# Band attention's query tiles projected between its steps, and rotary copies multiplied in place

## What was changed

Only the key tile and query tile 0 are projected ahead of the attention. Query tile f+1 is projected in the attention, after the transposes and values of the step that follows the first step with tile f; ACT's copies stand behind that step's exponentials, DVE's rotation behind the bounds of the next step's scores. The value tile is projected after the scores of step 0. ACT's copy for the rotation goes straight to the tile that DVE multiplies in place; the buffers `R4` (attention) and `R1` (retention) are gone.

```diff
+def next_query(us, i):
+    f = us[2 * i - 2][0] + 1 if 1 <= i <= len(us) // 2 and us[2 * i - 2][1] == 0 else 0
+    return f if f < HA // 2 else 0
...
-            queries_a()
+            for f in KEY_FIRST[:2]:
+                query_a(f)
             attend_a()
...
# TensorE, in attend_a
-                        if i == 1:
+                        if i == 0:
                             values_a()
...
                             fill(("Y", "A", l, j), calls)
+                        if next_query(us, i):
+                            query_a(next_query(us, i))
...
# ScalarE
-                    for i, f in enumerate(KEY_FIRST):
-                        if i >= 2:
-                            ahead(("qa", l, KEY_FIRST[i - 1], xc[-1]))
-                            act.wait_ge(qk_ready, (HB + len(KEY_FIRST)) * l + HB + i - 1)
...
-                        act.activation(R4[:, i % 2, :], b[:, :], ACT.Copy).then_inc(act_step, k.inc(act_step))
...
+                def query_a(f):
+                    i = KEY_FIRST.index(f)
+                    key = ("qa", l, f, "x")
+                    dst = qA[:, f, :] if f < 4 else kA[:, 0, :]
+                    act.wait_ge(filled, filled_at(key))
+                    if i < 2:
+                        act.wait_ge(dve_read, dve_at(("br", 1, l, 6 + i, xc[-1])))
+                    else:
+                        act.wait_ge(qk_ready, (HB + len(KEY_FIRST)) * l + HB + i - 1)
+                    b, turn = bank[plan.by_key[key].bank], SG[:, i % 2, 0:T]
+                    act.activation(dst[:, 0:T], b[:, :], ACT.Copy).then_inc(act_step, k.inc(act_step))
...
# ScalarE, in attend_a
                         for u in (2 * i, 2 * i + 1) if i < n else ():
                             softmax_row("A", us, u)
-                        if i == 1:
+                        if i == 0:
                             for c in xc:
                                 out_of(("va", l, c), ...)
+                        if i == 1:
                             rows_out("A", us, 0)
...
+                        if next_query(us, i):
+                            query_a(next_query(us, i))
...
# VectorE
-                        v.tensor_tensor(dst[:, 0:T], R4[:, i % 2, :], cosA, ALU.mult)\
...
+                    v.tensor_tensor(dst[:, 0:T], dst[:, 0:T], cosA, ALU.mult).then_inc(dve_step, k.inc(dve_step))
...
# VectorE, in attend_a, behind the bounds of step i
+                        if i and next_query(us, i - 1):
+                            query_a(next_query(us, i - 1))
...
# retention, first block: ScalarE, then VectorE
-                act.activation(R1[:, f % 2, :], b[:, :], ACT.Copy, scale=by).then_inc(act_step, k.inc(act_step))
+                dst = qT[:, f, :] if f < 4 else kT[:, f - 4, :]
+                act.activation(dst, b[:, :], ACT.Copy, scale=by).then_inc(act_step, k.inc(act_step))
...
-                v.tensor_tensor(dst, R1[:, f % 2, :], cosR, ALU.mult).then_inc(dve_step, k.inc(dve_step))
+                v.tensor_tensor(dst, dst, cosR, ALU.mult).then_inc(dve_step, k.inc(dve_step))
```

More of the change, by code:

```diff
@@ L308, in make_plan @@
         p.limit += QL - 1 + l
[L310 to L315, removed]
+        def query_a(f):
+            p.chunk(("qa", l, f), ("qa", l, f))
+            p.job(("qa", l, f, "x"), "A", [] if upd else [("qa", l, f)])
+            if upd:
+                p.job(("qa", l, f, "c"), "A", [("qa", l, f)])
         def values_a():
@@ L654, in build @@
         yT1 = place("yT1", F0 + 12288, 8, T)
-        R1, G1 = place("R1", F0 + 16384, 3, T), place("G1", F0 + 17920, 2, T)
+        G1 = place("G1", F0 + 17920, 2, T)
         unread, stats = place("unread", F0 + 16384, D), place("stats", F0 + 17408, TX, 2, 6)
@@ L712, in build @@
         Cr, Cs = place("Cr", B0 + 8192, KD, C), place("Cs", B0 + 10240, KD, C)
-        R4 = place("R4", B0, 3, T)
         LAT, KR = place("LAT", B0 + 1536, QL + KVL, A), place("KR", B0 + 5376, 1, A)
@@ L1333, in _, with query_a @@
                     linear(("va", l, "c"), ("vac", l), H2["c"], own_cols("c"))
[L1335 to L1338, removed]
+                def query_a(f):
+                    for c in xc:
+                        linear(("qa", l, f, c), ("qa", l, f), H2[c], own_cols(c))
                 def values_a():
@@ L1912, in _ @@
                     shift_x(l, j)
-                def queries_a():
-                    for i, f in enumerate(KEY_FIRST):
-                        if i >= 2:
-                            ahead(("qa", l, KEY_FIRST[i - 1], xc[-1]))
-                            act.wait_ge(qk_ready, (HB + len(KEY_FIRST)) * l + HB + i - 1)
[L1919 to L1924, removed]
-                        act.activation(R4[:, i % 2, :], b[:, :], ACT.Copy).then_inc(act_step, k.inc(act_step))
[L1926 to L1932, removed]
@@ new lines, in query_a @@
+                def query_a(f):
+                    i = KEY_FIRST.index(f)
[8 more added lines that the diff above has]
+                    act.activation(dst[:, 0:T], b[:, :], ACT.Copy).then_inc(act_step, k.inc(act_step))
+                    for at in (0, 64):
+                        act.activation(turn[at:at + 32, :], b[at + 32:at + 64, :], ACT.Copy)\
+                            .then_inc(act_step, k.inc(act_step))
+                    act.activation(turn[96:P, :], b[64:96, :], ACT.Copy).then_inc(act_step, k.inc(act_step))
+                    out_of(key, turn[32:64, :], slice(0, T), rows=32)
+                    if upd:
+                        out_of(("qa", l, f, "c"), dst[:, T:A], slice(0, C))
@@ L2774, in _, with query_a @@
                             .then_inc(res_ready, k.inc(res_ready))
[L2776 to L2780, removed]
-                        v.tensor_tensor(dst[:, 0:T], R4[:, i % 2, :], cosA, ALU.mult)\
[L2782 to L2785, removed]
+                def query_a(f):
+                    dst = qA[:, f, :] if f < 4 else kA[:, 0, :]
+                    tmp = SG[:, KEY_FIRST.index(f) % 2, 0:T]
+                    dve.wait_ge(act_read, act_at(("qa", l, f, "x")))
+                    v.tensor_tensor(dst[:, 0:T], dst[:, 0:T], cosA, ALU.mult).then_inc(dve_step, k.inc(dve_step))
+                    v.tensor_tensor(tmp, tmp, sinA, ALU.mult).then_inc(dve_step, k.inc(dve_step))
+                    dve.wait_ge(*k.own())
+                    v.tensor_tensor(dst[:, 0:T], dst[:, 0:T], tmp, ALU.add).then_inc(qk_ready, k.inc(qk_ready))
                 def attend_a():
```

## What the kernel has to compute

```python
(qa_x, ka_x, va_x, za_x, ...) = in_proj(hx, w_in)      # 8 query heads, 2 key heads of 64
qa, ka = apply_rope(qa_x, cos_a, sin_a), apply_rope(ka_x, cos_a, sin_a)
# blocks of 128 queries; keys of the block and its two neighbours, plus all 256 context keys
s_loc = einsum("bnqhgd,bnkhd->bnhgqk", qb, kw) * SCALE_A     # masked to |i - j| <= 128
s_ctx = einsum("bnqhgd,blhd->bnhgql", qb, k_ctx) * SCALE_A
p = softmax(concatenate([s_loc, s_ctx, s_sink], -1))
o = p_loc @ vw + p_ctx @ v_ctx
# layer 0 only (update_ctx): the context's own queries attend to the context keys too
```

## The kernel as it stood

| | before |
|---|---|
| time, median of 3 (lowest to highest) | 3373.33 us (3371.47 to 3377.61) |
| the profiled execution's own time | 3374.43 us |
| its span in the profile | 3372.7 us |
| PE busy | 3334.9 us, 99% |
| DVE busy | 2129.5 us, 63% |
| ACT busy | 1483.3 us, 44% |
| chain that ended last, by engine | PE 92%, DVE 3%, ACT 2%, issue 1%, DMA 1% |

### Its profile

The page is one execution under the profiler, slowest core; times in us unless marked ns, Lnnn a source line. Parts: engine busy times, 40 slices in busy tenths (PEclk is TensorE's granted clock), DMA queues, the critical chain, the costliest instruction groups (busy, mean ns, idle before and its releaser), DMA issues.

```text
span 3372.7 us, 50924 instructions
## 1 busy us (share of the span) xinstructions
PE 3334.9 (99%) x19621; PEld 2927.9 (87%) x19621; DVE 2129.5 (63%) x4041; ACT 1483.3 (44%) x2611; POOL 665.6 (20%) x549
## 2 busy tenths in 40 slices
PE   8999999999999999999999999999999999999999
PEld 6778887999999999999998678878888876777888
DVE  6577876899896668898885443353333655445444
ACT  5242334356767653333333552372212556446223
POOL 0000000037778943465450000000000000000000
PEclk9999999999999999999999999999999999999999
DMA  7544553379989999999993111102112321221223
GB/s 300 195 157 162 203 192 124 122 239 294 302 283 331 303 308 374 361 373 385 386 382 115 38 45 63 57 14 63 63 64 69 138 87 39 76 82 45 94 96 104
DMA packets 233280, 600.95 MB, mean 178 GB/s; under 512 B 20688, under 2 KB 104016, under 8 KB 230096
## 3 DMA queue, kind: packets, MB, share of 16 engines
q1 hardware_dynamic: 174384, 418.57, 35.9%
q0 software_dynamic: 36864, 134.23, 11.5%
q10 hardware_dynamic: 21792, 44.88, 3.6%
HBM read 537.84 MB, written 59.77 MB: 177 GB/s over the span
## 4 chain that ended last, share of the span: by engine, by line
PE 92%; DVE 3%; ACT 2%; issue 1%; DMA 1%; DVEq 0%; ACTq 0%
PE bank L958 62%; PE bank L1262 16%; PE bank L1231 3%; PE bank L1361 2%; PE bank L1066 2%; PE bank L1445 1%; PE bank L997 1%; PE bank L1041 1%; PE bank L1398 1%; DMA WR<-in_weights 1%; PE bank L1145 1%; DVE WL L2178 1%; ACT WH L1580 1%; ACT PTB L1612 0%; PE bank L1219 0%
## 5 line engine op out<-in xcount | busy, mean ns | idle before, releaser
L2178 DVE TENSOR_TENSOR WL<-WR,WH 128x1024 fp32r<-128x1024 f32 x522 | 639.6, 1227 | 505.8 <-ACT WH L1580 467.7
L1580 ACT ACTIVATE WH<-WR 128x1024 fp32r<-128x1024 f32 x522 | 551.1, 1060 | 658.5 <-PE bank L1262 315.2
L958 PE MATMUL bank<-Hh,WH 128*128 128x384 f32 (+1 forms) x1440 | 514.1, 357 | 1.6 <-DVE WL L2178 1.6
L958 PE MATMUL bank<-Hh,WL 128*128 128x384 f32 (+1 forms) x1440 | 504.4, 350 | 0.0
L958 PE MATMUL bank<-Hl,WH 128*128 128x384 f32 (+1 forms) x1440 | 504.3, 350 | 0.0
L958 PE MATMUL bank<-Hxh,WH 128*128 128x512 f32 x992 | 390.4, 394 | 2.5 <-DVE firsts L2805 2.5
L958 PE MATMUL bank<-Hxh,WL 128*128 128x512 f32 x992 | 387.5, 391 | 0.0
L958 PE MATMUL bank<-Hxl,WH 128*128 128x512 f32 x992 | 386.9, 390 | 0.0
L1262 PE MATMUL bank<-ah,WH 128*128 128x384 f32 x1024 | 342.1, 334 | 3.0 <-DVE WL L2178 3.0
L1262 PE MATMUL bank<-al,WH 128*128 128x384 f32 x1024 | 342.1, 334 | 0.0
L1262 PE MATMUL bank<-ah,WL 128*128 128x384 f32 x1024 | 342.1, 334 | 0.0
(11 more groups left out here) (432 smaller groups left out, 6210.1 us busy)
## 6 DMA issues: line engine op xcount, KB each, us to landing
WR<-in_weights SPq DMA_DIRECT2D x492, 512.0 KB, 3.9
WR<-in_vrows SPq DMA_DIRECT2D x128, 512.0 KB, 8.5
gelu_by_expert<-geU ACTq DMA_DIRECT2D x128, 192.0 KB, 4.6
gates_by_expert<-tab SPq DMA_DIRECT2D x24, 1024.0 KB, 8.2
geV<-gelu_by_expert SPq DMA_DIRECT2D x128, 192.0 KB, 6.7
Gt<-gates_by_expert SPq DMA_DIRECT2D x84, 256.0 KB, 7.4
wvec<-in_wvec SPq DMA_DIRECT2D x8, 1024.0 KB, 18.5
x_kept<-X ACTq DMA_DIRECT2D x1, 3072.0 KB, 10.7
```

The lines of the kernel that those rows point to most:

```text
L958: yield nc.tensor.matmul(b[0:rows, out_cols], a, r, start=n == 0, stop=n == len(pairs) - 1)
L1580: act.activation(WH[:, n % SLOTS, :, :].rearrange("p a b -> p (a b)"), WR[:, c % SLOTS, :, :].rearrange("p a b -> p (a b)"), ACT.Copy)\
L2178: v.tensor_tensor(WL[:, n % SLOTS, :, :].rearrange("p a b -> p (a b)"), WR[:, plan.splits[n] % SLOTS, :, :].rearrange("p a b -> p (a b)"), ...
```

## Timing with the edit

Run time stayed within half a per cent, up by 0.27%.

The changed kernel takes 3382.54 us (median; 3379.62 to 3388.12) against 3374.08 us for the kernel before in the same comparison: +8.5 us, ratio 1.0027 with a 95% interval of 1.002 to 1.0035. It is slower, by a quarter of a per cent. The profiled execution took 3387.68 us (span 3385.9), at the long end of those times, so its span is not set against the span before; waits and clocks of the stages are.

What follows compares the result with a forecast made beforehand. PE was taken to bound the kernel where the change acts; 1.6 + 2.2 + 3, about +7 us on 3373.3 us, gave a forecast of 3380 us, range 3373 to 3387 us.

Steps and rivals of the forecast that it cites:

- The direction and the cause: Start of the attention: first scores wait for query tile 0's rotation, 5.1 us, formerly covered by three projections; slower, chance 0.47.
- No gain from the new place: Steady attention steps: PE is busy for the whole 20 us window, so projecting three query tiles there fills no idle time.
- Layer 0's start: Layer 0, first scores: context part covers about 2.8 us of the rotation; PE idles 2.3 us against 0.7, +1.6 us.
- Layer 1's start: Layer 1, first scores: nothing covers the rotation; 5.1 us idle against 2.85, the 1.8 us clock loss again; +2.2 us.
- The later tiles of layer 1: Layer 1, between steps: 3.05 us of ACT copies precede transposes' copies and exponentials; PE waits about 1 us thrice, +3 us.
- The sum: Whole kernel: 1.6 + 2.2 + 3, about +7 us on 3373.3 us.
- The other side: Layer 1: earlier value projection removes old waits with low clock (4.6 us), ACT's slack takes copies; about 3372 us; faster 0.12.
- The buffers that are gone: Rotary copies in attention and retention: the copies that lose their buffers keep their sizes.

## Afterwards

### Why the prediction was right

**The direction and the cause.** The main cause is that TensorE (PE) now waits for the rotation of query tile 0 before the first scores: 2.3 us in layer 0 and 5.2 us in layer 1, where the kernel before waited 0.7 and 2.9 us. Three later projections used to run in that time. With the value projection moved ahead of those scores, and everything else of the change kept, the kernel took 3376.8 us instead of 3382.5: 5.7 of the surplus of 8.5 us went, all of it in layer 1 by the trace, since in layer 0 a wait for the bank of the value tile took the place. With query tile 1 projected ahead again as well, it took 3375.6 us, which cannot be told from the kernel before. The smaller part of the surplus does come from the projections that stayed between the steps, as told below.

**No gain from the new place.** The prediction held that the projections fill no idle time between the steps, since PE was busy throughout a steady window there. The profile after agrees: the matmuls are the same in number, and the 30 us window from 3040 us, in which PE had been busy for 30.00 us, has 28.61 us of work.

**Layer 0's start, forecast at +1.6 us.** The wait came as said: 2.3 us against 0.7 us. What the sum left out is the clock behind it. PE's granted clock had been 1.00 in this window and was 0.96 after, that is 40 x 0.04 = 1.6 us more. This is the largest term that was missing, and it is as large as the rise of the wait. The sum had no term for it; in the kernel before, the 0.7 us wait had left the clock of layer 0 at 1.00.

**Layer 1's start, forecast at +2.2 us.** The wait was 5.2 us against 2.9 us before, +2.3 us. The clock's loss did come again in the same size: 30 x 0.06 = 1.8 us before, 30 x 0.02 + 30 x 0.04 = 1.8 us after. The Trainium skill, page "TensorE: Matmul & The Clock Gate", section "What's actually happening", says that the array's default clock is the low one and that activity releases it. The trace agrees as far as it goes: the eight first score matmuls took 2.0 us behind the 5.2 us wait, at a granted clock of 0.50, against 1.06 us in a steady step.

**The later tiles of layer 1, forecast at +3 us.** PE waited 0.7 us at each, 2.2 us in all, at the place foreseen, but for another reason than the one given. The prediction had PE wait for exponentials that stand behind ACT's copies. The row of waits names ACT's last copy of the query tile itself: PE's jobs take eight PSUM banks in turn, the last transposes of the next step are the eighth job behind the tile and want its bank, and ACT empties that 3.1 us after it is filled. Counted from start to start, layer 1's transposes took 20.3 us against 17.1 us before, so these held banks cost about 3.2 us, more than the idle time that the view of waits counts. The forecast's 1 us for each was an estimate without a working, and that it fits is in part luck. Each projection between the steps also took about 0.2 us longer than one in a row of projections (5.63 against 5.44 us, from its first matmul to the next step's scores), some 1.2 us for the six, which was not forecast.

**The sum.** Waits and clock at either end, and the two stretches around the attention with the same matmuls in each kernel, in us, from the profiled executions; the last column is the measured time of the kernel:

| kernel | PE's waits in the two attentions | lost to the clock | sum | against before | the two stretches | against before | time measured against before |
|---|---|---|---|---|---|---|---|
| before | 3.6 | 1.8 | 5.4 | | 302.0 | | |
| changed | 9.7 | 3.4 | 13.1 | +7.7 | 311.7 | +9.7 | +8.5 |
| changed, value projection ahead of the first scores | 6.5 | 1.6 | 8.1 | +2.7 | 307.0 | +5.0 | +2.8 |
| changed, tile 1 projected ahead too | 4.5 | 0.0 | 4.5 | -0.9 | 304.3 | +2.3 | +1.6 |
| before, with the in-place copies alone | 3.6 | 1.8 | 5.4 | 0.0 | 301.9 | -0.1 | -1.5 |

The measured differences have 95% intervals, in the table's order, of 6.7 to 11.8, 0.7 to 6.7, -1.0 to 5.1 and -3.7 to 2.4 us, and each stretch's difference lies within them. Waits and clock alone fall short of the stretches by 2 to 3 us where projections stand between the steps. For the changed kernel what was said above closes that gap: 1.6 + 1.6 us at layer 0's start, 2.3 us at layer 1's, 3.2 us for the held banks and 1.2 us for the six projections are 9.9 us, against 9.7 us timed. So the uncovered rotation and the clock behind it are 5.5 us of it, and the place between the steps 4.4 us. That the 4.4 us would vanish with another place or with more banks was not tried; it is read from the trace. The forecast of +7 us had the three terms that it named right within 0.2 us and missed 2.8 us: the clock in layer 0 and the 0.2 us per projection.

**The other side, which did not come.** The strongest case against the forecast was that the earlier value projection would remove layer 1's old waits, 2.9 us and their low clock. Those waits did go, but the wait for the rotation stands ahead of the value projection and took their place with more.

**The buffers that are gone.** Multiplying in place instead of from a separate buffer, alone, gave 3372.5 us against 3374.0 us, ratio 0.9989 to 1.0007: no difference that can be measured.

### What to carry to other kernels

When work is taken from in front of a stage, ask first which latency it covered: here three projections were hiding a 5.1 us chain through two other engines, and the place they were moved to had no idle time to give. To hide such a chain, one block of work as long as the chain was enough here (5.4 us for 5.1), but look also at the ring of buffers: a tile that its reader empties late stops the job that is a whole ring behind it. Behind a new wait of 2.3 us on TensorE the lower clock cost another 1.6 us, and behind one of 2.0 us nothing, so carry the clock's loss as a chance wherever a new wait appears, not only where one was seen before. And time a stretch with the same matmuls at either end: idle time and the clock's loss together came out 2 to 3 us short of what such a stretch lost.

### What was not expected of the hardware

Waits of nearly the same length did not bring the same clock. With the value projection moved ahead, a wait of 2.3 us in layer 0 went with a mean granted clock of 0.96 over 40 us, and one of 2.0 us in layer 1 left it at 1.00; with tile 1 ahead too, 3.7 us of idle time in short pieces in layer 1 also left it at 1.00. In the kernel before, 1.0 and 1.9 us with only two score matmuls between them were followed by 0.94 over 30 us. What decides between them these runs do not show.
